# Input rows and constants queued one unit later; bias of the second attention branch taken behind queries and keys

### What does this kernel compute?

```python
# once per layer: modulation vectors from the conditioning, then a modulated RMSNorm of the rows
sh1, sc1, g1, sh2, sc2, g2 = split(c_act @ w_mod + b_mod, 6)
h  = rmsnorm(x, norm1) * (1 + sc1) + sh1            # the same for the context rows
# second attention branch (neighbourhood attention, 8 heads of 64)
qb = rmsnorm(heads(qB), qn_b);  kb = rmsnorm(heads(kB), kn_b)
bias = rpb[:, dr, dc]                               # relative position bias
s = where(col_valid, qb @ kb.T * 64 ** -0.5 + bias, -1e30)
p = softmax(concat([s, qb @ ckb.T * 64 ** -0.5]))   # latent and context keys
oB = p @ concat([vB, cvB])
```

### What does the change do?

The issue of the input rows moves from behind the third unit of `w_mod` to behind the fourth, that of the four constants from behind the fourth unit to behind the fifth (the first of `w_in`). In attnB the turn of the bias on TensorE moves behind the transposes of queries and keys, and its wait with it; the addition of the mask on VectorE moves behind the norm of queries and keys. Nothing is added or left out. The wait of VectorE for the arena's loads moves in attnA too, since both branches share the code.

```diff
-                if n == 2:
+                if n == 3:
                     for i, (name, half) in enumerate((("x", 0), ("x", 1), ("ctx", 0), ("ctx", 1))):
                         sp.dma_start(x_sb[:, i, :], t[name][0][P * half:P * (half + 1), :])\
                             .then_inc(S["x_in"], 16)
-                if n == 3:
+                if n == 4:
                     for name, dst in (("turn", turn[:, :]), ("iota", iota[:, :]), ("cos", cos[:, :, :]),
                                       ("sin", sin[:, :, :])):
                         sp.dma_start(dst, t[name]).then_inc(S["const_in"], 16)
...
@@ TensorE, attnA and attnB, behind tokens_major(...)
-                    if br == 1:
-                        pe.wait_ge(S["arena_in"], 16 * arena_in_count(r))
-                        for j in range(4 * LT):
-                            if j >= 4:
-                                pe.wait_ge(S["bias_ready"], at("bias_ready", j - 3))
-                            nc.tensor.matmul(bank[4 + j % 4][:, :], turn[:, :],
-                                             a["bias"][:, j // 4, 2 * (j % 4):2 * (j % 4) + 2, :], start=True, stop=True)\
-                                .then_inc(S["bias_turned"], 1)
-                        pe.wait_ge(S["bias_ready"], at("bias_ready", 4 * LT))
-
                     j = 0
                     for i in range(NT):
                         pe.wait_ge(S["prep_qk"], at("prep_qk", i + 1))
...
                     pe.wait_ge(S["qk_copied"], at("qk_copied", j))
+                    if br == 1:
+                        ...  # the ten lines taken out above
...
@@ VectorE, attnA and attnB, behind the squares and sums of queries and keys
-                    dve.wait_ge(S["arena_in"], 16 * arena_in_count(r))
-                    if br == 1:
-                        for j in range(4 * LT):
-
-                            dve.wait_ge(S["bias_turned"], at("bias_turned", j + 1))
-                            v.tensor_tensor(a["bias"][:, j // 4, 2 * (j % 4):2 * (j % 4) + 2, :],
-                                            bank[4 + j % 4][:, :].rearrange("p (h k) -> p h k", h=2),
-                                            a["mask"][:, j // 4, :].unsqueeze(1).broadcast_to([P, 2, SEQ]), ALU.add)\
-                                .then_inc(S["bias_ready"], 1)
                     for i in range(NT):
                         w = kw + (512 if i < nq else 0)
                         nh = w // HD
                         dve.wait_ge(S["prep_std"], at("prep_std", i + 1))
...
                             v.tensor_tensor(a["qk"][:, i, 0:w], a["qk"][:, i, 0:w], a["tmp"][:, 0:w], ALU.add)\
                                 .then_inc(S["prep_qk"], 1)
+                    dve.wait_ge(S["arena_in"], 16 * arena_in_count(r))
+                    if br == 1:
+                        ...  # the seven lines taken out above
                     if br == 1:
                         dve.wait_ge(S["bias_ready"], at("bias_ready", 4 * LT))
```

More of the change, by code:

```diff
@@ L782, in _ @@
                     pe.wait_ge(S["qk_copied"], at("qk_copied", j))
+                    if br == 1:
+                        pe.wait_ge(S["arena_in"], 16 * arena_in_count(r))
+                        for j in range(4 * LT):
+                            if j >= 4:
+                                pe.wait_ge(S["bias_ready"], at("bias_ready", j - 3))
+                            nc.tensor.matmul(bank[4 + j % 4][:, :], turn[:, :],
+                                             a["bias"][:, j // 4, 2 * (j % 4):2 * (j % 4) + 2, :], start=True, stop=True)\
+                                .then_inc(S["bias_turned"], 1)
+                        pe.wait_ge(S["bias_ready"], at("bias_ready", 4 * LT))
                     def scores(m):
@@ L1702, in _ @@
                                 .then_inc(S["prep_qk"], 1)
+                    dve.wait_ge(S["arena_in"], 16 * arena_in_count(r))
+                    if br == 1:
+                        for j in range(4 * LT):
+                            dve.wait_ge(S["bias_turned"], at("bias_turned", j + 1))
+                            v.tensor_tensor(a["bias"][:, j // 4, 2 * (j % 4):2 * (j % 4) + 2, :],
+                                            bank[4 + j % 4][:, :].rearrange("p (h k) -> p h k", h=2),
+                                            a["mask"][:, j // 4, :].unsqueeze(1).broadcast_to([P, 2, SEQ]), ALU.add)\
+                                .then_inc(S["bias_ready"], 1)
                     if br == 1:
```

### Where does the old version spend its time?

One profiled execution on the slowest core, in us unless ns is written; L12 is line 12 of the kernel. 1 busy time (PEld: TensorE's weight loads), 2 busy tenths in 40 slices (PEclk: granted clock), 3 DMA queues, 4 the chain that ended last, 5 costly groups with the idle time before them and its releaser, 6 DMA issues. The chain is left out here.

```text
span 3761.4 us, 28411 instructions
## 1 busy us (share of the span) xinstructions
PE 3102.7 (82%) x9458; PEld 1513.0 (40%) x9458; DVE 1916.5 (51%) x4302; ACT 802.6 (21%) x2176; POOL 1024.0 (27%) x938
## 2 busy tenths in 40 slices
PE   6989898999997777777777777798989986777776
PEld 3445545444442222332323222444558772222322
DVE  1464433011257667676766765355341157676754
ACT  2344332100211111111111111234331021111111
POOL 0010212000014444444444444110220004444443
PEclk8989999999999999999999999999999999999999
DMA  5112523221239999999999999522533429999997
GB/s 199 35 37 83 199 82 112 89 90 56 71 141 422 421 422 420 416 414 419 406 421 414 414 419 421 227 61 70 207 104 118 136 85 422 422 420 422 413 421 330
DMA packets 226887, 985.57 MB, mean 262 GB/s; under 512 B 18882, under 2 KB 71028, under 8 KB 128436
## 3 DMA queue, kind: packets, MB, share of 16 engines
q0 software_dynamic: 113792, 815.86, 52.7%
q1 hardware_dynamic: 110928, 167.26, 13.2%
q10 hardware_dynamic: 2020, 0.62, 0.1%
HBM read 982.64 MB, written 1.05 MB: 262 GB/s over the span
## 5 line engine op out<-in xcount | busy, mean ns | idle before, releaser
L1059 PE MATMUL banks<-ring,arena 128*128 128x512 f32 x1840 | 871.7, 619 | 284.4 <-ACT arena L1440 284.4
L1059 PE MATMUL banks<-arena 128*128 128x512 f32 x1232 | 587.4, 621 | 215.4 <-ACT arena L1440 215.4
L1929 DVE SCALAR_TENSOR_TENSOR arena<-ring,arena 128x1024 f32<-128x1024 f32 x460 | 559.5, 1225 | 360.1 <-DMA ring<-in_peer_uv,arena 356.5
L557 POOL DMA_INDIRECT ring<-in_peer_uv,arena x460 | 520.6, 1132 | 612.4 <-PE banks L1059 592.7
L557 POOL DMA_INDIRECT arena<-in_peer_uv,arena x308 | 353.0, 1146 | 1217.1 <-POOLq L623 784.0
L1059 PEld LDWEIGHTS banks<-ring,arena 128*128 128x128 f32 x1840 | 341.1, 194 | 811.5 <-ACT arena L1440 459.5
L1440 ACT ACTIVATE arena<-ident,arena 128x128 f32<-128x128 f32 x768 | 266.3, 394 | 1588.2 <-DVE arena L1936 1588.2
L706 PE MATMUL banks<-hT,ring 128*128 128x512 f32 (+1 forms) x1536 | 528.3, 498 | 2.9 <-ACTq L1452 2.9
L1929 DVE SCALAR_TENSOR_TENSOR arena<-arena 128x1024 f32<-128x1024 f32 x308 | 375.5, 1226 | 276.9 <-DMA arena<-in_peer_uv,arena 275.2
L1059 PEld LDWEIGHTS banks<-arena 128*128 128x128 f32 x1232 | 229.4, 195 | 570.3 <-ACT arena L1440 304.9
L706 PEld LDWEIGHTS banks<-hT,ring 128*128 128x128 f32 x1536 | 291.0, 191 | 219.0 <-issue 197.1
(11 more groups left out here) (233 smaller groups left out, 2611.2 us busy)
## 6 DMA issues: line engine op xcount, KB each, us to landing
ring<-in_w_mod SPq DMA_DIRECT2D x24, 2048.0 KB, 13.2
ring<-in_w_in SPq DMA_DIRECT2D x34, 1024.0 KB, 5.4
ring<-in_w_in SPq DMA_DIRECT2D x16, 2048.0 KB, 8.5
ring<-in_w_pq SPq DMA_DIRECT2D x8, 2048.0 KB, 8.1
ring<-in_w_oc SPq DMA_DIRECT2D x8, 1024.0 KB, 8.0
ring<-in_w_out SPq DMA_DIRECT2D x4, 2048.0 KB, 7.7
ring<-in_peer_uv,arena POOLq DMA_INDIRECT x460, 13.6
arena<-in_peer_uv,arena POOLq DMA_INDIRECT x308, 13.6
```

Source lines behind the costliest of these rows:

```text
L557: pool.indirect_dma_start(out=slots[k % R], out_offset=None, in_=table, in_offset=bass.IndirectOffsetOnAxis(ap=e["idx"][:, i, k % PK:k % P ...
L1059: last = nc.tensor.matmul(bank[i % 2 + 2 * c][:, :], e["diag"][:, g % DB, :], slots[k % R][:, D + 512 * c:D + 512 * (c + 1)], start=(k % P ...
L1929: v.scalar_tensor_tensor(out=e["junk"][:, g % 2, :], in0=slots[(g - first) % R][:, 0:D], scalar=1.0, in1=e["tok"][:, i, :], op0=ALU.mult, ...
```

### How long did it take before?

| what | before |
|---|---|
| median of the timed runs | 3764.53 us (3763.77 to 3766.11) |
| the profiled execution | 3763.21 us |
| its span in the profile | 3761.4 us |
| mean granted clock of TensorE | 0.965 |
| TensorE busy | 3102.7 us (82%) |
| VectorE busy | 1916.5 us (51%) |
| ScalarE busy | 802.6 us (21%) |
| GpSimd busy | 1024.0 us (27%) |
| HBM read | 982.64 MB, 262 GB/s over the span |
| weight units of `w_mod`, issue to landing | 13.2 us each (2048 KB) |

### Did it help?

The edit saved 0.56% of the run time.

| what | before | after |
|---|---|---|
| median, first chip | 3765.32 us (3763.77 to 3768.04, 4 runs) | 3743.60 us (3740.23 to 3745.18, 4 runs) |
| ratio to before | | 0.9944, 95% interval 0.9933 to 0.9956 |
| the profiled execution, its span | 3763.21, 3761.4 us | 3740.23, 3738.4 us |
| mean granted clock of TensorE | 0.965 | 0.970 |
| TensorE, VectorE, ScalarE busy | 3102.7, 1916.5, 802.6 us | 3090.4, 1916.9, 801.3 us |

The change makes the kernel 0.56% faster. VectorE and ScalarE do the same work in the same time; what shrank is waiting, and 12 us of TensorE's busy time, the same instructions at a higher mean granted clock.

What follows compares the result with a forecast made beforehand. It took the order of dependent steps between barriers to bind, not bandwidth or throughput. Savings of 8.1 + 0.9 + 1 + 6.2 + 1.3, about 17.5 us, gave 3747.0 us, between 3742.0 and 3753.5.

Steps and rivals of the forecast that it cites:

- its mechanism: attnB: the norm of queries and keys, some 11 us, moves into VectorE's idle time of 18.3 us under the value products.
- Attention branch, first layer: First layer's attnB: scores start at about 250.4, 8.1 us saved; 0.9 more from full clock, perhaps 1 in the loop.
- Attention branch, second layer: Second layer's attnB: 18.2 us between value products and scores become about 12, as six parts are transposed; 6.2 saved.
- First stage: First stage: rows and fourth unit swap places, rows land near 39.8, stage ends at 45.7 instead of 47.1; 1.4 saved.
- The way in which the change could have cost time: First stage and attnB: late rows and constants, loop set by later bias and lowered clock; near 3768 us, no own chance.

### Why the prediction came out as it did

The forecast was 3747.0 us (3742.0 to 3753.5), 17.5 us below the 3764.5 us that it started from. Measured were 3743.6 us, 21.7 us below the kernel before timed beside it, and a gain of 19.4 us when the change was timed again on another chip. The main cause of the gain is one step of VectorE: the norm of queries and keys (11.1 us in the first layer's second attention branch) left the chain between the value products and the scores, and went into 18.3 us in which VectorE had been idle. With this order changed on VectorE alone, and nothing else, the kernel took 3742.1 us against 3761.2 before, as fast as with the whole change (3741.8 on the same chip). In the profiled executions, 23.0 us apart, the second attention branches of both layers make up 17.2 us, the first stage 2.4 and all other stages 3.4. The forecast had 16.2, 1.3 and nothing: its mechanism was right where the change acts, and the part that it left out is most of the difference.

- Attention branch, first layer. Forecast: scores 8.1 us earlier, 0.9 more as TensorE would still be at its full clock, about 1 in the loop behind; 10.0 in all. Measured: 9.7 up to VectorE's first score step, 1.1 in the rest of the stage, 10.8 in all (101.6 to 90.8 us). The mechanism was right. The small surplus is in the copies: transposes and copies took 4.8 us to the start of the bias, forecast 5.4. The forecast's own terms, 0.6 us for the last value copy and eight copies at 0.54, add up to only 4.9; it named nothing for the other half microsecond, and the copies ran back to back at 0.5 us each. The first eight score products took 1.99 us instead of 3.78, which is the 0.9 us from the higher clock.
- Attention branch, second layer. Forecast 6.2 us, measured 6.5 up to the first score step and 6.4 in the whole stage (81.2 to 74.8 us). Here the loop gave nothing more.
- First stage. Forecast: the rows land where the fourth unit landed, near 39.8 us, and the stage ends 1.4 us earlier (1.3 in its sum). The landing was right: 21.3 us after the first product, as the fourth unit had been before. The term was still too small, and that size was missed: counted from the first product the stage is 2.0 to 2.3 us shorter, as ScalarE needed 5.1 us from the landing to the end of the stage and not 5.9. The constants, now behind one unit more, held up nobody. In the total this is not resolved: with the queue order alone the kernel took 3761.24 us against 3761.16, ratio 0.9996 with an interval of 0.9987 to 1.0006.
- All other stages. The forecast put them at zero, and that step failed. In the profiled execution the first attention branch (attnA) of the first layer took 1.5 us longer, gla0 behind the second branch 1.8 longer, gla1 with merge 5.6 less and attnA of the second layer 1.0 less, 3.4 us less in all of the 23.0 between the profiled spans. This was no accident of one execution of the changed kernel, since the whole change run again gave each of these stages within 0.2 us. But the stages' instructions are the same, and each difference shows in something that the forecast didn't follow. AttnA goes with TensorE's granted clock at its start (0.87 instead of 1.00 over twelve microseconds in the first layer, 1.00 instead of 0.85 over ten in the second). Gla0 goes with a weight transfer that TensorE waited for 4.0 us instead of 2.4. Gla1 with merge goes with the clock again (0.93 instead of 0.86 over the fifty microseconds around merge's start; merge's first sixteen products took 7.13 us instead of 9.27). With the bias moved but the old queue order, the same instructions from attnA on gave 158.0 us in gla0 and 486.0 from gla1 to norm2, instead of 159.5 and 481.4. What decides where the clock falls stays open. For attnA of the first layer the start time alone is ruled out: started at 57.98 us with the bias moved and at 57.90 in the kernel before, it took 153.2 and 151.8 us.
- The way in which the change could have cost time, a loop behind the bias at a lowered clock together with rows that land late, did not come about: the first layer's loop ran at a higher clock than before (0.86 and 1.00 in the two stretches from the scores on, against 0.66), and the rows landed at 39.3 us, forecast 39.8.
- The order on TensorE, bias or transposes first, played no part up to the scores: with the old order there and the new one on VectorE the stretch from value products to scores took 13.8 and 12.8 us, with both new 13.9 and 12.9.

### What carries over to other kernels?

When an engine waits for another one's product in the middle of its program, look for work behind that wait that is ready already: here 11 us of it sat behind the wait for the bias, and moving it ahead on that one engine took 10.1 and 6.6 us off the two stages and made the kernel as fast as the whole change did. Price such a move on the chain that is left, link by link from rows of the trace. A clock that no longer falls can add to it, but not everywhere: it was worth 0.9 us up to the scores in the first layer, whose loop behind gained another 1.1 us, and nothing in the second layer. Swapping two transfers in a queue is worth only the work that each of them releases, and gains of 2 us in 3761 have to be read in their stage, counted from a common event, as the total doesn't show them. Differences of a few microseconds in stages that the change leaves alone can repeat from run to run and still not be work that the change saved: here they were a clock that fell elsewhere and a transfer that landed later. Compare kernels with one part of the change each before putting them into the account.

### What did the runs show of the hardware?

- Two executions of the same kernel agreed closely in the stages that differ between kernels: attnA, gla0 and gla1 to norm2 took 153.3, 159.5 and 481.4 us in one and 153.3, 159.4 and 481.4 in the other. Between kernels gla1 to norm2 took either 481.4 to 481.5 or 486.0 to 487.1. It started at 459.0, 459.2 and 459.5 us where it was short, and at 460.0, 466.0 and 469.1 where it was long.
- The Trainium skill ("TensorE: Matmul & The Clock Gate", section "What's actually happening") says that the activity monitor runs freely, and that the place where the clock changes depends on when work meets it. That the places moved between kernels is in line with this; here they also repeated between two executions of one kernel, whose stages agreed within 0.2 us.
- Thirty-two float32 transposes straight behind the value products took 3.66 us at a granted clock of 1.00. Behind a pause of 3.6 us the first eight took 1.10 us and each later group of eight, at a granted clock of 0.50, 1.97 us.
- Transposes alone were followed by a rise of the clock. In the first norm of the changed kernel TensorE stood idle for 2.77 us and then ran only transposes from 46.78 us on; the granted clock was 0.50 up to 51.8 us and 1.00 from 51.9 us to the end of the stage.
- GpSimd and VectorE were slower side by side. In gla1 a GpSimd step of 128x512 took 1.05 us by itself and 2.02 to 2.04 us beside VectorE's products of 128x1024, which took 1.22 us by themselves and 2.06 to 2.08 beside it.
- The first weight unit's product, released by its landing, started between 17.44 and 18.47 us in the three executions with the old order of loads; the first landing thus varied by 1 us.
